# Top-128 routing on 128 partitions: one search for places per four rounds, ScalarE copying the searched states, and later weight loads behind the first gather

## The chip, the core and the metric

One core of a Trainium2 chip. Its engines are TensorE (PE), VectorE (DVE), ScalarE (ACT), GpSimd (POOL) and SyncE (SP, which here only issues DMAs); each works through its own queue, and semaphores tie them together. The metric is the device time of one execution in microseconds, the median of several.

## What is computed

A hybrid encoder layer on 1024 tokens of 1024 channels in f32: a token mixer (gated linear attention and latent attention, merged by gates), then an expert-choice feed-forward layer. Only the second part matters here:

```python
def expert_choice_ffn(x, g_ffn, w_router, w_gate_e, w_up_e, w_down_e):
    B, S, D = x.shape
    cap = EC_CAPACITY * S // N_EXPERTS
    h = rmsnorm(x, g_ffn)
    aff = jax.nn.softmax((h @ w_router).astype(jnp.float32), axis=-1)
    vals, idx = lax.top_k(aff.transpose(0, 2, 1), cap)
    xe = jax.vmap(lambda hb, ib: hb[ib])(h, idx)
    a = jnp.einsum('becd,edf->becf', xe, w_gate_e)
    u = jnp.einsum('becd,edf->becf', xe, w_up_e)
    ye = jnp.einsum('becf,efd->becd', jax.nn.silu(a) * u, w_down_e)
    ye = ye * vals[..., None].astype(ye.dtype)
    ...
    out = jax.ops.segment_sum(ye.reshape(-1, D), flat, num_segments=B * S)
```

Each of the 16 experts picks its 128 tokens of highest affinity, runs them through three 1024x1024 matrices, and adds the weighted results to the rows of its tokens.

## The kernel before

All engines' programs are written out by hand, in the order in which each engine runs them. The token mixer ends at about 1331 us of the span. What follows:

**Softmax and store.** DVE makes the softmax of the router's logits in `aff` (128 tokens on partitions, 8 tiles, 16 experts; L2462 to L2469). Between its steps it scales the last tile of normalised rows in two halves (`last_scale`, L2403). The second half lets SyncE store that tile of `h2` and of the residual (L935, L936).

**Routing.** PE transposes `aff` in four steps to 32 partitions of 512 values in PSUM bank 0 (L1549): partition 2 x 16 stands for an expert and a half of the tokens. Each half row gives its own sorted top 128. DVE does that in `CAP // 8` = 16 rounds: `max` finds the eight largest values (L2477), `max_index` their places (L2478), `match_replace` writes -1 over them into the other of two buffers `affT` (L2480). Every step waits for the one before (`Steps.link`), except that the replacement does not wait for the search. ACT then copies the values in reverse order (L3100), DVE turns the places to f32, once in order and once reversed (L2482, L2483). PE transposes the four 32x128 tiles to 128 partitions (L1556) and DVE merges the two halves: the larger of the value at rank i of one half and rank 127 - i of the other, with its place, gives `val_c` and `idx_c` (L2488 to L2497). Meanwhile PE runs 44 transposes of the identity whose results nobody reads (`keep_running`, L1074).

**Gather.** POOL gathers the 128 rows of expert 0 from DRAM into `xe` (L1034), one gather per expert. PE transposes them (L1067), ACT and DVE make a high and a low part of them (L3061, L1651).

**Weights.** Each expert has 24 units of 128x1024 f32 (512 KB): 8 of the gate, 8 of up, 8 of down. SyncE loads them to a ring of 24 raw slots (`w_raw`, L949) after the stores of the rows have landed (L937 to L939). ACT makes the high part of a unit (`split`, L3048, w_hi, L3054), once the pair of units that it belongs to has landed, DVE the low part (L2501, w_lo, L1651); both parts go to rings of 8. PE multiplies with `three` matmuls per half of a unit, six per unit (L1078 to L1080). A raw slot is free again when DVE has made the low part.

**Order of the queues around the routing.** SyncE: 16 units (gate and up of expert 0), 8 units (gate of expert 1), then a wait for the first gather (`xe_in`, L956), then all other units, each behind its own wait for a free slot. ACT: exponentials, `split` of units 0 to 3 (L3097), the reversed copy of the values (L3100), the rows of expert 0, `split` of units 4 to 15 and so on. DVE: softmax, routing, low parts of units 0 to 3, the rows of expert 0, and so on.

Of the kernel before, what the change touches and what calls it, by code (L numbers as in the profile page):

```python
# [8 lines left out]
P = 128  # L9
# [3 lines left out]
U32 = mybir.dt.uint32  # L13
ALU = mybir.AluOpType
ACT = mybir.ActivationFunctionType
AX = mybir.AxisListType.X


S = 1024
D = 1024  # L20
NT = S // P
# [37 lines left out]


CREDIT = 1


SUMS = 7
# [138 lines left out]
def hybrid_layer(nc, x, positions, g_mix, w_in, gla_wa2_f, gla_ba_f, gla_wa2_b, gla_ba_b, gla_onorm,  # L203
# [27 lines left out]
    with ExitStack() as ctx:  # L231
        def sb_in(stack, name, shape, dt=F32):
            return stack.enter_context(nc.sbuf_tensor(name, shape, dt))
# [196 lines left out]
        with route_mem:  # L430
            w_raw = sb_in(route_mem, "w_raw", [P, RAW, UNIT])
            w_hi = sb_in(route_mem, "w_hi", [P, RING, UNIT], F32R)
            w_lo = sb_in(route_mem, "w_lo", [P, RING, UNIT], F32R)
            aff = sb_in(route_mem, "aff", [P, NT, NE])
            affT = sb_in(route_mem, "affT", [2 * NE, 2, S // 2])
            top_v = sb_in(route_mem, "top_v", [2 * NE, CAP])
            top_i = sb_in(route_mem, "top_i", [2 * NE, CAP], U32)
            top_f = sb_in(route_mem, "top_f", [2 * NE, CAP])
            top_rev = sb_in(route_mem, "top_rev", [2 * NE, 2, CAP])
            halves = sb_in(route_mem, "halves", [P, 8, NE])  # L440
            xe = sb_in(route_mem, "xe", [P, D])
            xeT_hi = sb_in(route_mem, "xeT_hi", [P, KD, CAP], F32R)
            xeT_lo = sb_in(route_mem, "xeT_lo", [P, KD, CAP], F32R)
            silu_g = sb_in(route_mem, "silu_g", [P, 2, HALF])
            act_r = sb_in(route_mem, "act_r", [P, 2, HALF])
            act_T_hi = sb_in(route_mem, "act_T_hi", [P, KD, CAP], F32R)
            act_T_lo = sb_in(route_mem, "act_T_lo", [P, KD, CAP], F32R)
            ye = sb_in(route_mem, "ye", [P, D])
            val_s = sb_in(route_mem, "val_s", [P, 1])


        tile_io = [sem(f"tile_io{t}") for t in range(NT)]
# [118 lines left out]
        top_tr = sem("top_tr")  # L571

        gate_io = Later(g_mix_in, 16)
        ckv_parts = Later(xn, NT)
        w_kv_parts = Later(ssq_x, NT)
        pair_in = Later(small_in, 16 * 10)
# [96 lines left out]
        def _(sp):  # L673
# [268 lines left out]
            def load_unit(e, unit, n, turn=0):  # L942

                m, k = unit
                if n >= FIRST:
                    sp.wait_ge(lo_ok, turn * UNITS + n - RAW + 1 + SPARE)
                w = {"g": w_gate_e, "u": w_up_e, "d": w_down_e}[m]
                src = w[bass.ds(e, 1)].rearrange("a (k p) f -> p (a k) f", p=P)[:, k, :]
                sp.dma_start(w_raw[:, n % RAW, :], src).then_inc(raw_in[n % RAW // 2], 16)  # L949

            sp.wait_ge(lg_mm, NT)
            for n in range(FIRST):
                load_unit(0, TURN[n], n)
            for k in range(KD):
                load_unit(1, TURN[k], FIRST + k)
            sp.wait_ge(xe_in, 16)  # L956
            with sp.Fori(0, NE - 2) as e:
                for u, unit in enumerate(TURN[KD:]):
                    load_unit(e if unit[0] == "d" else e + 1, unit, FIRST + KD + u, e)
# [104 lines left out]
        def _(pe):  # L1064
# [479 lines left out]
            rows_T(7, (1,))  # L1544
            logits(7)

            pe.wait_ge(soft, 6)
            for j in range(4):
                mm = pe.transpose(ps[0:2 * NE, 0, j * P:(j + 1) * P],  # L1549
                                  aff[:, 2 * j:2 * j + 2, :].rearrange("p a e -> p (a e)"), ident[:])  # L1550
            mm.then_inc(aff_tr, 1)

            pe.wait_ge(top_ok, 2)
            pe.wait_ge(top_rev_ok, 1)
            for j, src in enumerate((top_v[:], top_f[:], top_rev[:, 0, :], top_rev[:, 1, :])):
                mm = pe.transpose(ps[:, 2, 2 * NE * j:2 * NE * (j + 1)], src, ident[0:2 * NE, 0:2 * NE])  # L1556
            mm.then_inc(top_tr, 1)
            keep_running(5, 44)

# [84 lines left out]
        def _(dve):  # L1644
# [809 lines left out]
            ffn_mean(7)  # L2454


            dve.wait_ge(lg_mm, NT)
            dve.wait_ge(rstd, FFN_MEANS + NT)
            lg = ps[:, 7, 0:NT * NE].rearrange("p (a b e) -> p a b e", a=4, b=2)
# [6 lines left out]
            dve.wait_ge(soft_exp, 1)  # L2466
            s.link(dve.tensor_reduce(stat[:, 9, :], aff[:], AX, ALU.add))
            s.link(dve.reciprocal(stat[:, 10, :], stat[:, 9, :]))
            s.mark(dve.tensor_tensor(aff[:], aff[:], stat[:, 10, :].unsqueeze(2).broadcast_to((P, NT, NE)), ALU.mult))  # L2469


            last_scale(1)
            dve.wait_ge(aff_tr, 1)
            t = Steps(dve, affT_ok)
            for r in range(CAP // 8):
                src, v8 = affT[:, r % 2, :] if r else ps[0:2 * NE, 0, :], top_v[:, 8 * r:8 * r + 8]
                t.link(dve.max(v8, src))  # L2477
                t.mark(dve.max_index(top_i[:, 8 * r:8 * r + 8], v8, src))  # L2478
                if r + 1 < CAP // 8:
                    t.link(dve.match_replace(affT[:, (r + 1) % 2, :], v8, src, -1.0))  # L2480
            t.wait()
            dve.tensor_copy(top_rev[:, 1, ::-1], top_i[:]).then_inc(top_ok, 1)  # L2482
            dve.tensor_copy(top_f[:], top_i[:]).then_inc(top_ok, 1)  # L2483


            dve.wait_ge(top_tr, 1)
            at = ps[:, 2, 0:8 * NE].rearrange("p (a e) -> p a e", e=NE)
            t.link(dve.tensor_copy(halves[:, 5:8, :], at[:, 5:8, :]))  # L2488
# [73 lines left out]
        def _(act):  # L2562
# [533 lines left out]

            for n in range(4):  # L3097
                split(n)
            act.wait_ge(affT_ok, 3 * (CAP // 8) - 2)
            nc.scalar.activation(top_rev[:, 0, ::-1], top_v[:], ACT.Copy).then_inc(top_rev_ok, 1)  # L3100
            rows_in(0)
            for n in range(4, FIRST):
                split(n)
# [40 lines left out]
```

## Time and profile before

| | us |
|---|---|
| median of 3 runs (lowest to highest) | 1946.63 (1946.33 to 1947.75) |
| the profiled execution | 1945.29 |
| its span, first to last instruction | 1943.3 |
| PE busy in the span | 1881.8 (97%) |
| DVE busy | 1391.7 (72%) |
| ACT busy | 1049.3 (54%) |
| TensorE clock granted, mean | 0.987 |

The span is that of the profiled execution alone. An engine's busy time says how much it did, not what held up the end; for that the chain of work that ended last is read, and then the stretch in which an engine stands still. "Idle before, released by" tells what an engine waited for. Times in the rows are microseconds from the span's start unless marked ns.

### The profile page before, as it was taken

What the parts mean: (1) busy time and instruction counts of PE and PEld (TensorE: products, weight loads), DVE (VectorE), ACT (ScalarE), POOL (GpSimd) and SP (SyncE); (2) the same over time, 40 slices, a digit from 0 to 9 for tenths busy, and PEclk for the clock granted to TensorE, in tenths of its full rate; (3) what the DMA queues carried; (4) which work ended last, traced back from release to release, by engine and by line L of the source; (5) the groups of instructions that cost most, each with busy time, mean ns of one, the idle gap of its engine ahead of it and who ended that gap; (6) DMA issues with size and microseconds to landing.
All of it is one profiled execution on the core that took longest, in us unless ns stands there. A gap on an engine that the chain in (4) does not pass through costs nothing.

```text
span 1943.3 us, 27074 instructions
## 1 busy us (share of the span) xinstructions
PE 1881.8 (97%) x9428; PEld 1598.5 (82%) x9428; DVE 1391.7 (72%) x1955; ACT 1049.3 (54%) x1726; POOL 135.8 (7%) x147
## 2 busy tenths in 40 slices
PE   9999999999999999999999999994799999999997
PEld 8988888888878888888888888884688888888886
DVE  4478777778865656657765348546799898998986
ACT  6476666555552434344434223321577777877775
POOL 1021101001000000000000000000000101001010
PEclk9999999999999999999999999997899999999999
DMA  6110000000321202022444463535899999999992
GB/s 208 44 43 7 23 23 18 23 25 18 125 62 32 66 23 77 11 76 87 139 156 150 140 205 109 184 130 197 318 379 400 391 401 399 392 400 390 400 391 77
DMA packets 147481, 327.57 MB, mean 169 GB/s; under 512 B 18080, under 2 KB 72736, under 8 KB 147232
## 3 DMA queue, kind: packets, MB, share of 16 engines
q1 hardware_dynamic: 142640, 309.59, 43.1%
q0 software_dynamic: 4752, 16.78, 3.4%
q8 instruction: 57, 0.93, 0.2%
q14 instruction: 32, 0.26, 0.0%
HBM read 287.92 MB, written 38.40 MB: 168 GB/s over the span
## 4 chain that ended last, share of the span: by engine, by line
PE 91%; DVE 5%; ACT 2%; DMA 1%; issue 1%; POOL 1%; SPq 0%; DVEq 0%; ACTq 0%; POOLq 0%
PE ps L1078 24%; PE ps L1080 24%; PE ps L1079 24%; PE ps L1067 7%; PE ps L1165 3%; PE ps L1373 1%; PE ps L1204 1%; PE ps L1203 1%; PE ps L1385 1%; PE ps L1357 1%; PE ps L1527 1%; PE ps L1383 1%; DVE top_i L2478 1%; DVE top_v L2477 1%; DMA xs<-in_x 1%
## 5 line engine op out<-in xcount | busy, mean ns | idle before, releaser
L1651 DVE TENSOR_TENSOR w_lo<-w_raw,w_hi 128x1024 fp32r<-128x1024 f32 x384 | 442.5, 1218 | 54.1 <-ACT w_hi L3054 53.9
L3054 ACT ACTIVATE w_hi<-w_raw 128x1024 fp32r<-128x1024 f32 x384 | 370.8, 1053 | 12.4 <-DMA w_raw<-in_w_gate_e 12.1
L1078 PE MATMUL ps<-w_hi,xeT_hi 128*128 128x512 f32 x512 | 201.0, 393 | 1.9 <-DVE xeT_lo L1651 1.0
L1080 PE MATMUL ps<-w_hi,xeT_lo 128*128 128x512 f32 x512 | 199.6, 390 | 0.0
L1079 PE MATMUL ps<-w_lo,xeT_hi 128*128 128x512 f32 x512 | 199.3, 389 | 0.0
L1651 DVE TENSOR_TENSOR d_lo<-d_raw,d_hi 128x1024 fp32r<-128x1024 f32 (+1 forms) x66 | 67.1, 1027 | 123.1 <-ACT d_hi L2716 118.5
L1078 PE MATMUL ps<-hT_parts,d_hi 128*128 128x512 f32 x368 | 144.7, 393 | 0.0
L1080 PE MATMUL ps<-hT_parts,d_lo 128*128 128x512 f32 x368 | 143.4, 390 | 0.0
L1079 PE MATMUL ps<-hT_parts,d_hi 128*128 128x512 f32 x368 | 143.3, 389 | 0.0
L985 POOL TENSOR_TENSOR stat<-stat,minus_half 128x4 f32<-128x4 f32 (+3 forms) x56 | 54.3, 971 | 1177.7 <-DVE stat L1648 1177.6
L1886 DVE TENSOR_REDUCE row_max<-ps 128x1 f32<-128x1024 f32 x64 | 78.3, 1224 | 79.1 <-PE ps L1204 79.1
L2716 ACT ACTIVATE d_hi<-d_raw 128x1024 fp32r<-128x1024 f32 x42 | 44.6, 1061 | 134.6 <-PE ps L1080 73.8
L1078 PEld LDWEIGHTS ps<-w_hi,xeT_hi 128*128 128x128 f32 x512 | 96.1, 188 | 22.4 <-DVE w_lo L1651 1.3
L1078 PE MATMUL ps<-d_hi,hT_parts 128*128 128x512 f32 x288 | 112.6, 391 | 0.0
L1080 PEld LDWEIGHTS ps<-w_hi,xeT_lo 128*128 128x128 f32 x512 | 96.1, 188 | 20.0
L1080 PE MATMUL ps<-d_hi,hT_parts 128*128 128x512 f32 x288 | 112.1, 389 | 0.0
L1079 PE MATMUL ps<-d_lo,hT_parts 128*128 128x512 f32 x288 | 112.1, 389 | 0.0
L1079 PEld LDWEIGHTS ps<-w_lo,xeT_hi 128*128 128x128 f32 x512 | 96.2, 188 | 19.2
L1078 PE MATMUL ps<-w_hi,act_T_hi 128*128 128x512 f32 x256 | 101.0, 395 | 0.8 <-ACT ye L3077 0.8
L1079 PE MATMUL ps<-w_lo,act_T_hi 128*128 128x512 f32 x256 | 99.7, 389 | 0.0
L1080 PE MATMUL ps<-w_hi,act_T_lo 128*128 128x512 f32 x256 | 99.7, 389 | 0.0
L1651 DVE TENSOR_TENSOR pT_lo<-ps,pT_hi 128x512 fp32r<-128x512 f32 x128 | 82.0, 682 | 0.7 <-ACT pT_hi L2699 0.2
(436 smaller groups left out, 4343.7 us busy)
## 6 DMA issues: line engine op xcount, KB each, us to landing
w_raw<-in_w_gate_e SPq DMA_DIRECT2D x128, 512.0 KB, 6.9
w_raw<-in_w_up_e SPq DMA_DIRECT2D x128, 512.0 KB, 6.9
w_raw<-in_w_down_e SPq DMA_DIRECT2D x128, 512.0 KB, 5.8
d_raw<-in_w_in SPq DMA_DIRECT2D x80, 256.0 KB, 3.3
gates_T<-stage SPq DMA_DIRECT2D x16, 512.0 KB, 2.6
sg<-gates_T SPq DMA_DIRECT2D x16, 512.0 KB, 3.6
stage<-mla_out_T SPq DMA_DIRECT2D x12, 512.0 KB, 5.3
xs<-in_x SPq DMA_DIRECT2D x8, 512.0 KB, 12.4
```

Source lines behind the costliest of these rows:

```text
L985: pool.tensor_tensor(dst, dst, minus_half[:, 0:dst.shape[1]], ALU.pow).then_inc(done, 1)
L1067: ins = pe.transpose(ps[0:rows, bank, j * P:(j + 1) * P], src, ident[:])
L1078: pe.matmul(out_ap, a_hi, b_hi, start=start, stop=False)
L1079: pe.matmul(out_ap, a_hi, b_lo, start=False, stop=False)
L1080: return pe.matmul(out_ap, a_lo, b_hi, start=False, stop=stop)
L1165: mm = pe.matmul(out_ap, src[:, k, toks], w[:, k, :], start=k == 0, stop=k == kc - 1)
L1203: pe.matmul(bank, qr_T[:, q], kr_T[i % 2][:, cols], start=False, stop=False)
L1204: mm = pe.matmul(bank, qr_T[:, q], kr_lo[i % 2][:, cols], start=False, stop=True)
L1651: return dve.tensor_tensor(dst, whole, high.bitcast(F32), ALU.subtract)
L1886: dve.tensor_reduce(row_max[:, n:n + 1], ps[:, 2 * (n % 2):2 * (n % 2) + 2, :], mybir.AxisListType.XY, ALU.max, negate=True).then_inc(max_ ...
L2716: nc.scalar.activation(d_hi[:, n % 2, :], d_raw[:, n % 2, :], ACT.Copy).then_inc(d_hi_ok, 1)
L3054: nc.scalar.activation(w_hi[:, n % RING, :], w_raw[:, n % RAW, :], ACT.Copy).then_inc(hi_ok, 1)
```

## The change

The transposed affinities stand four times, one copy on each group of 32 partitions: DVE first copies `aff` fourfold into `seen[:, 1, :]`, and PE transposes that to all 128 partitions. `max` and `match_replace` work on 128 partitions, on four equal copies. The search no longer runs in each round. In round r ACT copies the state that `max` looked at from partition group r % 4 to the same group of `seen`, and its eight values to `seen_v`; after four rounds the four groups hold four successive states, and one `max_index` finds the places of all four rounds (`find`). The result is multiplied with a mask (`own`) so that each group keeps only its own round's places, and a matmul with `fold` sums the four groups. The replacement in round r >= 2 waits for ACT's copies of rounds 0 to r - 1. The values are copied in reverse by ACT as before, from partitions 0 to 31. On SyncE the wait for the first gather stands ahead of the eight loads for expert 1's gate instead of behind them.

```diff
@@ -59,6 +59,11 @@
 
 
 CREDIT = 1
+
+
+COPIES = P // (2 * NE)
+ROUNDS = CAP // 8
+CALLS = ROUNDS // COPIES
 
 
 SUMS = 7
@@ -432,11 +437,14 @@
             w_hi = sb_in(route_mem, "w_hi", [P, RING, UNIT], F32R)
             w_lo = sb_in(route_mem, "w_lo", [P, RING, UNIT], F32R)
             aff = sb_in(route_mem, "aff", [P, NT, NE])
-            affT = sb_in(route_mem, "affT", [2 * NE, 2, S // 2])
-            top_v = sb_in(route_mem, "top_v", [2 * NE, CAP])
-            top_i = sb_in(route_mem, "top_i", [2 * NE, CAP], U32)
-            top_f = sb_in(route_mem, "top_f", [2 * NE, CAP])
-            top_rev = sb_in(route_mem, "top_rev", [2 * NE, 2, CAP])
+            affT = sb_in(route_mem, "affT", [P, 2, S // 2])
+            top_v = sb_in(route_mem, "top_v", [P, CAP])
+            seen_v = sb_in(route_mem, "seen_v", [P, 2, 8])
+            top_i = sb_in(route_mem, "top_i", [P, CALLS, 8], U32)
+            fold = sb_in(route_mem, "fold", [P, 2 * NE])
+            own = sb_in(route_mem, "own", [P, CALLS, 3 * COPIES])
+            top_at = sb_in(route_mem, "top_at", [P, 2, CAP])
+            top_vr = sb_in(route_mem, "top_vr", [2 * NE, CAP])
             halves = sb_in(route_mem, "halves", [P, 8, NE])
             xe = sb_in(route_mem, "xe", [P, D])
             xeT_hi = sb_in(route_mem, "xeT_hi", [P, KD, CAP], F32R)
@@ -447,6 +455,7 @@
             val_s = sb_in(route_mem, "val_s", [P, 1])
+            seen = sb_in(route_mem, "seen", [P, 2, S // 2])
@@ -571,6 +580,10 @@
         top_tr = sem("top_tr")
 
         gate_io = Later(g_mix_in, 16)
+        max_r = Later(trig_arg, 2)
+        cut_r = Later(trig, 2)
+        seen_ok = Later(gate_hi_ok, NT)
+        find_ok = Later(v_hi_ok, 2 * MH)
         ckv_parts = Later(xn, NT)
         w_kv_parts = Later(ssq_x, NT)
         pair_in = Later(small_in, 16 * 10)
@@ -951,9 +964,9 @@
             sp.wait_ge(lg_mm, NT)
             for n in range(FIRST):
                 load_unit(0, TURN[n], n)
+            sp.wait_ge(xe_in, 16)
             for k in range(KD):
                 load_unit(1, TURN[k], FIRST + k)
-            sp.wait_ge(xe_in, 16)
             with sp.Fori(0, NE - 2) as e:
                 for u, unit in enumerate(TURN[KD:]):
                     load_unit(e if unit[0] == "d" else e + 1, unit, FIRST + KD + u, e)
@@ -1544,16 +1557,19 @@
             rows_T(7, (1,))
             logits(7)
 
-            pe.wait_ge(soft, 6)
+            pe.wait_ge(soft, 7)
             for j in range(4):
-                mm = pe.transpose(ps[0:2 * NE, 0, j * P:(j + 1) * P],
-                                  aff[:, 2 * j:2 * j + 2, :].rearrange("p a e -> p (a e)"), ident[:])
+                mm = pe.transpose(ps[:, 0, j * P:(j + 1) * P], seen[:, 1, j * P:(j + 1) * P], ident[:])
             mm.then_inc(aff_tr, 1)
 
             pe.wait_ge(top_ok, 2)
             pe.wait_ge(top_rev_ok, 1)
-            for j, src in enumerate((top_v[:], top_f[:], top_rev[:, 0, :], top_rev[:, 1, :])):
-                mm = pe.transpose(ps[:, 2, 2 * NE * j:2 * NE * (j + 1)], src, ident[0:2 * NE, 0:2 * NE])
+            for j, src in enumerate((top_v[0:2 * NE], top_at[:, 0, :], top_vr[:], top_at[:, 1, :])):
+                out = ps[:, 2, 2 * NE * j:2 * NE * (j + 1)]
+                if j % 2:
+                    mm = pe.matmul(out, src, fold[:], start=True, stop=True)
+                else:
+                    pe.transpose(out, src, ident[0:2 * NE, 0:2 * NE])
             mm.then_inc(top_tr, 1)
             keep_running(5, 44)
 
@@ -2454,6 +2470,9 @@
             ffn_mean(7)
 
 
+            dve.tensor_reduce(fold[:], ident[:].rearrange("p (g r) -> p r g", g=COPIES), AX, ALU.add)
+            dve.tensor_reduce(own[:, 0, 0:COPIES], ident[:].rearrange("p (g r) -> p g r", g=COPIES), AX, ALU.add)
+
             dve.wait_ge(lg_mm, NT)
             dve.wait_ge(rstd, FFN_MEANS + NT)
             lg = ps[:, 7, 0:NT * NE].rearrange("p (a b e) -> p a b e", a=4, b=2)
@@ -2466,23 +2485,44 @@
             dve.wait_ge(soft_exp, 1)
             s.link(dve.tensor_reduce(stat[:, 9, :], aff[:], AX, ALU.add))
             s.link(dve.reciprocal(stat[:, 10, :], stat[:, 9, :]))
-            s.mark(dve.tensor_tensor(aff[:], aff[:], stat[:, 10, :].unsqueeze(2).broadcast_to((P, NT, NE)), ALU.mult))
+            s.link(dve.tensor_tensor(aff[:], aff[:], stat[:, 10, :].unsqueeze(2).broadcast_to((P, NT, NE)), ALU.mult))
+            four = seen[:, 1, :].rearrange("p (j c r) -> p j c r", j=NT // 2, c=COPIES)
+            pairs = aff[:].rearrange("p (j a) e -> p j (a e)", a=2)
+            for t in (4, 5):
+                dve.wait_ge(tile_io[t], 32)
+            s.mark(dve.tensor_copy(four, pairs.unsqueeze(2).broadcast_to((P, NT // 2, COPIES, 2 * NE))))
 
 
             last_scale(1)
             dve.wait_ge(aff_tr, 1)
+
+            def find(c):
+                dve.wait_ge(seen_ok.sem, seen_ok.at(COPIES * (c + 1)))
+                dve.max_index(top_i[:, c, :], seen_v[:, c % 2, :], seen[:, c % 2, :]).then_inc(find_ok.sem, 1)
+
+            for r in range(ROUNDS):
+                src, v8 = affT[:, r % 2, :] if r else ps[:, 0, :], top_v[:, 8 * r:8 * r + 8]
+                if r:
+                    dve.wait_ge(cut_r.sem, cut_r.at(r))
+                dve.max(v8, src).then_inc(max_r.sem, 1)
+                if r and r % COPIES == 0:
+                    find(r // COPIES - 1)
+                if r + 1 < ROUNDS:
+                    dve.wait_ge(max_r.sem, max_r.at(r + 1))
+                    if r >= 2:
+                        dve.wait_ge(seen_ok.sem, seen_ok.at(r))
+                    dve.match_replace(affT[:, (r + 1) % 2, :], v8, src, -1.0).then_inc(cut_r.sem, 1)
+            find(CALLS - 1)
+            dve.wait_ge(find_ok.sem, find_ok.at(CALLS))
+            dve.tensor_tensor(top_at[:, 0, :].rearrange("p (c g v) -> p c g v", c=CALLS, g=COPIES),
+                              top_i[:].unsqueeze(2).broadcast_to((P, CALLS, COPIES, 8)),
+                              own[:, 0, 0:COPIES].unsqueeze(1).unsqueeze(3).broadcast_to((P, CALLS, COPIES, 8)),
+                              ALU.mult).then_inc(top_ok, 1)
+            dve.wait_ge(top_ok, 1)
+            dve.tensor_copy(top_at[:, 1, ::-1], top_at[:, 0, :]).then_inc(top_ok, 1)
+
+
             t = Steps(dve, affT_ok)
-            for r in range(CAP // 8):
-                src, v8 = affT[:, r % 2, :] if r else ps[0:2 * NE, 0, :], top_v[:, 8 * r:8 * r + 8]
-                t.link(dve.max(v8, src))
-                t.mark(dve.max_index(top_i[:, 8 * r:8 * r + 8], v8, src))
-                if r + 1 < CAP // 8:
-                    t.link(dve.match_replace(affT[:, (r + 1) % 2, :], v8, src, -1.0))
-            t.wait()
-            dve.tensor_copy(top_rev[:, 1, ::-1], top_i[:]).then_inc(top_ok, 1)
-            dve.tensor_copy(top_f[:], top_i[:]).then_inc(top_ok, 1)
-
-
             dve.wait_ge(top_tr, 1)
             at = ps[:, 2, 0:8 * NE].rearrange("p (a e) -> p a e", e=NE)
             t.link(dve.tensor_copy(halves[:, 5:8, :], at[:, 5:8, :]))
@@ -3096,8 +3136,16 @@
 
             for n in range(4):
                 split(n)
-            act.wait_ge(affT_ok, 3 * (CAP // 8) - 2)
-            nc.scalar.activation(top_rev[:, 0, ::-1], top_v[:], ACT.Copy).then_inc(top_rev_ok, 1)
+            for r in range(ROUNDS):
+                c, g = divmod(r, COPIES)
+                rows = slice(2 * NE * g, 2 * NE * (g + 1))
+                if c >= 2:
+                    act.wait_ge(find_ok.sem, find_ok.at(c - 1))
+                act.wait_ge(cut_r.sem, cut_r.at(max(r, 1)))
+                nc.scalar.activation(seen[rows, c % 2, :], affT[rows, r % 2, :] if r else ps[rows, 0, :], ACT.Copy)
+                act.wait_ge(max_r.sem, max_r.at(r + 1))
+                nc.scalar.activation(seen_v[rows, c % 2, :], top_v[rows, 8 * r:8 * r + 8], ACT.Copy).then_inc(seen_ok.sem, 1)
+            nc.scalar.activation(top_vr[:, ::-1], top_v[0:2 * NE], ACT.Copy).then_inc(top_rev_ok, 1)
             rows_in(0)
             for n in range(4, FIRST):
                 split(n)
```

## Rows read from the trace of the kernel before

**Rows 1.** the page, the chain that ended last, shares of the span by engine

```profile
PE 91%; DVE 5%; ACT 2%; DMA 1%; issue 1%; POOL 1%; SPq 0%; DVEq 0%; ACTq 0%; POOLq 0%
```

**Rows 2.** busy time by stretch; columns in the first line

```profile
core 0: us, PE busy (x) PEld busy (x) DVE busy (x) ACT busy (x) POOL busy (x), PEclk, DMA share, GB/s
1360.00:1370.00 10.00, 0.00 (x0) 0.00 (x0) 9.66 (x24) 0.31 (x1) 0.00 (x0) 0.50 1.03 410
1376.00:1380.00 4.00, 4.00 (x32) 3.91 (x30) 1.14 (x2) 0.25 (x1) 0.00 (x0) 0.83 0.38 129
1445.00:1480.00 35.00, 35.00 (x164) 29.16 (x163) 31.58 (x32) 27.61 (x32) 4.07 (x3) 1.00 1.03 395
```

**Rows 3.** the chain around the routing: start, us, what

```profile
1331.29 1.77 PE ps L1527 x16
...
1336.57 0.70 DVE top_v L2477
...
1370.80 0.63 PE ps L1556 x4
1371.43 7.84 PE ps L1074 x44
1379.27 0.45 PE ps L1067 x4
```

**Rows 4.** the timeline of DVE, one round of the search: start, us, what

```profile
1338.74 0.68 DVE L2477 MAX8 top_v<-affT 32x8 f32<-32x512 f32 x1
1339.45 0.08 DVE L2478 MATCH_VALUE_LOAD top_i<-top_v,affT 32x8 f32 x1
...
1340.13 0.06 DVE L2480 MATCH_VALUE_LOAD affT<-top_v,affT 32x8 f32 x1
...
1340.89 0.68 DVE L2477 MAX8 top_v<-affT 32x8 f32<-32x512 f32 x1
```

**Rows 5.** groups by shape, DVE and ACT: busy us, mean ns, idle before

```profile
L1850 DVE COPY qR<-qR 128x256 f32<-128x256 f32 x16 | 4.7, 293 | 0.6
L1908 DVE COPY obS<-ps 128x512 f32<-128x512 f32 x16 | 10.9, 683 | 4.4 <-PE ps L1080 4.4
L2835 ACT ACTIVATE near<-near 128x8 f32<-128x8 f32 x8 | 1.7, 209 | 22.3 <-DVE bT L2042 22.3
```

**Rows 6.** the timeline of ACT; in brackets idle before, and its releaser

```profile
1344.52 2.00 ACT L3054 ACTIVATE w_hi<-w_raw 128x1024 fp32r<-128x1024 f32 x2 [10.15 <-DMA w_raw<-in_w_gate_e]
1348.42 2.00 ACT L3054 ACTIVATE w_hi<-w_raw 128x1024 fp32r<-128x1024 f32 x2 [1.90 <-DMA w_raw<-in_w_gate_e]
1369.61 0.31 ACT L3100 ACTIVATE top_rev<-top_v 32x128 f32<-32x128 f32 x1 [19.19 <-DVE top_v L2477]
1379.75 1.08 ACT L3061 ACTIVATE xeT_hi<-ps 128x512 fp32r<-128x512 f32 x2 [9.83 <-PE ps L1067]
```

**Rows 7.** the timeline of SyncE's queue: start, us of issuing, what

```profile
1336.49 0.43 SPq L936 DMA_DIRECT2D layer_out<-carry  x1
1340.06 3.70 SPq L949 DMA_DIRECT2D w_raw<-in_w_gate_e  x8
...
1349.95 10.61 SPq L949 DMA_DIRECT2D w_raw<-in_w_gate_e  x8
1378.62 8.32 SPq L949 DMA_DIRECT2D w_raw<-in_w_up_e  x8
```

**Rows 8.** the timeline of DVE, ends of the softmax and of the search

```profile
1335.15 0.29 DVE L2469 TENSOR_TENSOR aff<-aff,stat 128x128 f32<-128x128 f32 x1
1335.36 0.74 DVE L2408 SCALAR_TENSOR_TENSOR h2b<-carry,stat,g_ffn_b 128x512 f32<-128x512 f32 x1
...
1370.40 0.22 DVE L2482 CAST top_rev<-top_i 32x128 f32<-32x128 uint32 x1
```

**Rows 9.** the timeline of POOL, the first gather

```profile
1372.69 2.14 POOL L1034 DMA_INDIRECT xe<-h_rows,idx_c  x1 [41.52 <-DVE val_c L2497]
```

**Rows 10.** waits of SyncE's queue, 1380 to 1943 us: total, times, longest

```profile
SPq L949 <- DVE w_lo L1651: 312.0, 355, 5.2
```

## The prediction

> **What bounds the kernel now.** I read the chain of work that ended last first. TensorE (PE) carries 91% of it and VectorE (DVE) 5% [rows 1]. Then the windows, to see where that 5% lies. In 1445 to 1480 us, as in every later stretch of the experts, PE is busy 35.00 of 35 us at clock 1.00; in 1360 to 1370 us PE runs nothing, DVE is busy 9.66 of 10 us and the DMA engines move 410 GB/s [rows 2]. So the experts are bound by PE, and the only place where this change can act is the routing stage: about 34 us in which PE stands still. What shortens or lengthens that stage moves everything behind it by the same amount.
>
> Its chain [rows 3]: after the four transposes of the affinities the first MAX8 starts at 1336.57. Sixteen rounds on DVE follow, and PE comes back at 1370.80 with four small transposes (0.63 us), then 44 filler transposes that hold the clock (`keep_running`, 7.84 us), then the transposes of the gathered rows at 1379.27.
>
> One round [rows 4]: MAX8 starts at 1338.74, the search (load of eight values, FIND_INDEX8) at 1339.45, the replacement at 1340.13, the next MAX8 at 1340.89. So 0.71 us for the maximum, 0.68 for the search, 0.76 for the replacement, 2.15 in all.
>
> **What the change removes.** Sixteen searches become four. A round without one is 0.71 + 0.76 = 1.47 us. All these operations have 512 elements per partition before and after; only the partitions grow from 32 to 128. A PSUM copy of 128x512 takes 683 ns [rows 5], a MAX8 of 32x512 0.68 us [rows 4], so I charge the extra partitions nothing. Twelve searches less are 12 x 0.68 = 8.2 us, if DVE can run freely.
>
> **What it adds: ScalarE (ACT) in every round.** Round r's source must be copied to `seen` before DVE overwrites it. The replacement of round r, from r = 2 on, waits for `seen_ok` to reach r. ACT needs per round one copy of 32x512 and one of 32x8. Two ACT copies of 512 elements take 1.08 us together [rows 6], so 0.49 us is one's pace if a single one takes 0.59; an ACT operation on 8 elements takes 209 ns [rows 5]. That is 0.7 us of ACT in a round of 1.47, so in steady running ACT is not the limit. The order of its queue is. The new loop stands behind `for n in range(4): split(n)`, and these four splits wait for the first weights. ACT does splits 0 and 1 at 1344.52, splits 2 and 3 from 1348.42 for 2.00 us, to 1350.42, each pair as its DMA lands [rows 6]. Before, nothing on DVE waited for ACT here: the reversed copy behind the splits was not due until 1369.61 [rows 6]. Now the replacement of round 2 is, and DVE would reach it by about 1340.7. Behind it on DVE stands the whole rest of the search, and behind that PE, the gather and the experts. DVE stands still for some 11 us.
>
> **When ACT is free.** The first weight load is issued at 1340.06, when the last store, issued at 1336.49, has landed [rows 7]. That store follows `last_scale(1)`, which starts at 1335.36, 0.21 us after the last product of the softmax, 0.29 us long, has started [rows 8]. Now the fourfold copy (`four`, 128x512, SBUF to SBUF) stands between them, with a wait: `last_scale(1)` starts at 1335.15 + 0.29 + 0.03 + d instead, 0.11 + d later, less some 0.08 in which one operation's start covers the end of the one before: 0.03 + d. For d: 293 ns for 256 elements SBUF to SBUF, 683 for 512 from PSUM [rows 5]. Going on from the first at two elements per ns gives 0.43; at the pace of the other, 0.68. The nearer row is the first, so d = 0.43 and the loads, and ACT with them, are 0.46 us late. (The Trainium skill, "VectorE: DVE Perf Modes", "What auto-detection actually checks", gives a copy the double rate when source and destination are in SBUF and their outermost dimensions are even, and does not ask about a broadcast in the middle, which none of the rows here has. By that rule d is 0.43; if a broadcast spoils it the time is 0.25 us more.)
>
> **From there to PE.** ACT is free at 1350.42 + 0.46 = 1350.88. Two rounds of copies are due: between 1.2 and 1.4 us, I take 1.30, plus 0.04 for the hand-over: DVE's replacement of round 2 starts at 1352.22. Then
> - twelve rounds of 1.47 up to the replacement of round 14: 17.64
> - three searches inside them: 3 x 0.68 = 2.04
> - the replacement of round 14 and the last MAX8: 0.76 + 0.71 = 1.47
> - ACT's copy of the last eight values with two hand-overs: 0.21 + 0.08 = 0.29
> - the last search: 0.75
> - the product with `own`, at 0.29 like the 128x128 product, and the reversed copy at 0.22 like the cast of before [rows 8], with three hand-overs of 0.04: 0.63
>
> 22.82 us in all: PE starts at 1375.04 instead of 1370.80, **4.24 us late**. The sum counts a second, already satisfied wait per round at nothing; bound 0 to 0.04 x 13 = 0.5 us.
>
> **On PE.** The wider affinity transposes and the two small sums for `fold` and `own` are hidden (the first by DVE's 11 us standstill, the sums by its idle time ahead of the softmax); without that cover they'd cost a few tenths. Two of the four last transposes become full matmuls with 128x128 weights. Sixteen f32 matmuls of 16 columns take 1.77 us at the full clock [rows 3], 0.11 each, so twice that at half clock, which 1360 to 1370 us shows; a small transpose takes some 0.1 there. I add 2 x 0.1 = 0.2 us, bounds 0 to 0.4. The 44 filler transposes stay. The first gather is issued at 1372.69 [rows 9]; SyncE, which waits for it, goes on at 1378.62 [rows 7], and the chain has PE at the filler until 1379.27 [rows 3]. So a faster gather gives nothing, and the filler's 7.84 us are kept. They hang on when the clock comes back to 2.4 GHz; sooner by a microsecond is worth 0.5 us, and there the gather stops it. I take zero, with -0.5 to +0.3.
>
> **The moved loads.** Eight units of expert 1's gate were issued at 1349.95 over 10.61 us, while DMA was otherwise free; now they go behind the first gather, and on SyncE's queue all `up` and `down` loads stand behind them [rows 7]. Gain: they no longer share the DMA engines with the gather. They hardly did: the engines run at 129 GB/s in 1376 to 1380 us [rows 2], and the filler covers the rest. Cost: 8 x 512 KB at 410 GB/s is 10.2 us of transfers put where DMA is wanted. But 16 units are in SBUF at the gather. PE runs six matmuls on a unit and 164 instructions in 35 us [rows 2], so at least 6 x 35/164 = 1.28 us a unit, 20 us of work. The `up` loads that follow the gather in the kernel before took 8.32 us to issue [rows 7]; at that pace all eight gate units have landed some 16 us after the gather. Later units slip by about 10 us, against a lead: SyncE waits 312 us in 355 waits for DVE to free raw slots [rows 10], so DMA keeps ahead of PE by nearly the ring's 24 units and would still have about 16. I charge nothing; if the cover were gone, up to 10.2 us.
>
> **Sum.** 4.24 + 0.2 = **+4.4 us**. The profiled execution took 1945.29 us (span 1943.3), so 1949.7 by itself; it lies 1.34 under the median of the runs. On the median 1946.63 that is **1951.0 us**. Bounds: +3.3 (searches that overlap, no extra on PE, the clock 0.5 sooner, ACT's copies at 1.2) to +5.5 (d = 0.68, second waits 0.5, PE +0.4, clock +0.3).
>
> **Rivals.**
> *B, DVE is not held (faster).* If ACT's copies of rounds 0 and 1 were done by 1340.7, the routing would run as meant. The affinities are ready 0.46 us later than before, so the first MAX8 is at 1337.0, the replacement of round 2 at 1337.0 + 0.71 + 2 x 1.47 = 1340.7, PE 22.8 us later, at 1363.5, 7.3 us sooner; with PE's 0.2 that is 1939.5 us. It decides at the landing of the first two pairs of weights: it needs them seven microseconds sooner, or ACT passing over waiting splits. Nothing here shows either. (The Trainium skill, "PSUM — Partial Sum Buffer", "Engine vs sequencer instructions", calls ScalarE's queue strict FIFO, which speaks against this rival.)
> *C, the moved loads starve PE (slower still).* The deciding point is the split of unit 16, about 20 us after the first gather, and after it the lead in the second expert. If the lead is used up, up to 10.2 us more: 1961. Against it: 16 units in SBUF and SyncE's waits for slots.
> *D, the same by size.* The same mechanism as forecast, ending at its lower bound, +3.3 to +3.9.
>
> **How the numbers follow.** About 0.2%, 3.9 us, is what a measurement of this kernel can tell from no change. Forecast's mechanism 0.84, of which above 3.9 us 0.66 and below it (D) 0.18; B 0.07; C 0.09. Slower 0.66 + 0.09 = 0.75, same 0.18, faster 0.07. The range takes the bounds and a few tenths for the median: 1949.2 to 1953.2; it leaves out B, C and a little.
>
> **What would show it.** In the profile after: DVE idle for about 11 us before a MATCH_REPLACE8, released by ACT's copy of eight values; ACT's splits 2 and 3 ending at about 1350.9 and its first `seen` copy right behind; rounds at 1.47 us afterwards; the small transposes at about 1375. Wrong would be: no such idle time (B); ACT waiting for `w_raw` in splits 16 and later, with PE idle (C); rounds well above 1.47, which would mean that 128 partitions or ACT's copies cost something.

## The result and the profile after

The kernel became slower: median 1954.58 us (1951.82 to 1955.27, 6 runs) against 1946.57 us (1946.14 to 1947.75), ratio 1.0038, 95% interval 1.0025 to 1.0051. The forecast was 1951.0 with a range up to 1953.2: the direction and the main mechanism held, the size did not. The same kernel run again in a later group gave 1952.97 against 1946.21 (11 and 27 runs), ratio 1.0024 [1.0015, 1.0033]; the medians are 8.0 and 6.8 us apart, the means 7.4 and 5.3. A single execution of either kernel differs from the next by several microseconds, and a part of this section is about that.

The profiled execution took 1955.27 us, span 1953.4 against 1943.3. VectorE (DVE), timeline; in brackets idle time before and who ended it:

```profile
1336.82 0.29 DVE L2488 TENSOR_TENSOR aff<-aff,stat 128x128 f32<-128x128 f32 x1
1337.14 0.43 DVE L2493 COPY seen<-aff 128x512 f32<-128x512 f32 x1
1337.48 0.74 DVE L2424 SCALAR_TENSOR_TENSOR h2b<-carry,stat,g_ffn_b 128x512 f32<-128x512 f32 x1
...
1341.82 0.69 DVE L2507 MAX8 top_v<-affT 128x8 f32<-128x512 f32 x1
1354.13 0.09 DVE L2514 MATCH_VALUE_LOAD affT<-top_v,affT 128x8 f32 x1 [11.61 <-ACT seen_v L3147]
...
1355.65 0.09 DVE L2514 MATCH_VALUE_LOAD affT<-top_v,affT 128x8 f32 x1
...
1376.79 0.23 DVE L2522 COPY top_at<-top_at 128x128 f32<-128x128 f32 x1
```

The line of 1354.13 is the forecast's: the replacement of round 2 stands still for 11.61 us and ScalarE's copy of eight values releases it. Before, no such wait was there and a round took 2.15 us [rows 4]; now it takes 1.52 (1354.13 to 1355.65). ScalarE (ACT), timeline:

```profile
1350.70 2.00 ACT L3094 ACTIVATE w_hi<-w_raw 128x1024 fp32r<-128x1024 f32 x2 [1.91 <-DMA w_raw<-in_w_gate_e]
1352.61 0.57 ACT L3145 ACTIVATE seen<-ps 32x512 f32<-32x512 f32 x1
1353.08 0.19 ACT L3147 ACTIVATE seen_v<-top_v 32x8 f32<-32x8 f32 x1
1353.30 0.63 ACT L3145 ACTIVATE seen<-affT 32x512 f32<-32x512 f32 x1
1353.84 0.19 ACT L3147 ACTIVATE seen_v<-top_v 32x8 f32<-32x8 f32 x1
```

The splits of units 2 and 3 wait for their DMA, end at 1352.70 (1350.42 before [rows 6]), and the copies of rounds 0 and 1 come right behind, 0.57 and 0.63 us each. ScalarE passed over nothing, as the Trainium skill says of its queue ("PSUM — Partial Sum Buffer", "Engine vs sequencer instructions"). TensorE (PE), timeline:

```profile
1377.07 0.31 PE L1572 MATMUL ps<-ident,top_v 32*128 32x32 f32 x1 [38.33 <-DVE top_at L2522]
1377.31 0.64 PE L1570 MATMUL ps<-fold,top_at 128*128 128x32 f32 x2
1377.87 0.31 PE L1572 MATMUL ps<-ident,top_vr 32*128 32x32 f32 x1
1378.11 0.64 PE L1570 MATMUL ps<-fold,top_at 128*128 128x32 f32 x2
1378.56 6.75 PE L1087 MATMUL ps<-ident 128*128 128x128 f32 x44
1387.04 1.09 PE L1080 MATMUL ps<-ident,xe 128*128 128x128 f32 x8 [1.73 <-DMA xe<-h_rows,idx_c]
1389.11 0.79 PE L1091 MATMUL ps<-w_hi,xeT_hi 128*128 128x512 f32 x1 [0.97 <-DVE xeT_lo L1667]
1389.70 0.63 PE L1092 MATMUL ps<-w_lo,xeT_hi 128*128 128x512 f32 x1
```

Three things differ from [rows 3]. Each matmul with `fold` is two instructions, and the four small operations take 1.69 us (chain of work: 1377.07 to 1378.76) instead of 0.63. The 44 filler transposes take 6.75 us, not 7.91 (the timeline's figure before; 7.84 in the chain), and end before the rows are there: PE waits 1.73 us for the gather. And the first expert matmuls take 0.63 us instead of 0.39; before, the second of them was

```profile
1381.46 0.39 PE L1079 MATMUL ps<-w_lo,xeT_hi 128*128 128x512 f32 x1
```

Busy time by stretch shows why; after PE busy (x), PEld, DVE, ACT and POOL comes the granted clock, then DMA share and GB/s:

```profile
1384.00:1385.00 1.00, 1.00 (x12) 1.00 (x10) 0.45 (x1) 0.00 (x0) 0.00 (x0) 1.00 0.88 352
1386.00:1387.00 1.00, 0.00 (x0) 0.00 (x0) 0.00 (x0) 0.00 (x0) 0.00 (x0) 1.00 0.00 0
1389.00:1390.00 1.00, 0.89 (x2) 0.80 (x3) 0.86 (x3) 1.00 (x2) 0.72 (x3) 0.50 1.03 406
1392.00:1393.00 1.00, 1.00 (x5) 0.81 (x4) 1.00 (x2) 1.00 (x2) 0.00 (x0) 0.79 1.00 397
```

The clock had come back to 2.4 GHz during the filler, PE had nothing to do in 1386 to 1387, and from 1389 on the clock is at 1.2 GHz again until 1392.5. The same happened in this execution far ahead of the change, at 546 us, behind a PE gap of 1.9 us that both kernels have (columns: PE busy, granted clock, DMA):

```profile
546.00:548.00 2.00, 2.00 (x6) 0.50 0.00 0
```

There it cost 1.6 us and has nothing to do with the change. SyncE's queue and POOL, timelines:

```profile
1342.19 3.71 SPq L962 DMA_DIRECT2D w_raw<-in_w_gate_e  x8
...
1387.02 3.74 SPq L962 DMA_DIRECT2D w_raw<-in_w_gate_e  x8
```

```profile
1380.01 2.14 POOL L1047 DMA_INDIRECT xe<-h_rows,idx_c  x1 [47.26 <-DVE val_c L2537]
...
1414.40 1.33 POOL L1047 DMA_INDIRECT xe<-h_rows,idx_c  x1 [24.65 <-PE ps L1080]
```

The third gather before:

```profile
1404.86 1.35 POOL L1034 DMA_INDIRECT xe<-h_rows,idx_c  x1 [23.09 <-PE ps L1067]
```

The first gather is issued 7.32 us later than before [rows 9], and seen landed by SyncE 7.01 us after that, where it took 5.93 [rows 7, 9]. Put together, how late each point is against the kernel before:

| point | before | after | late by |
|---|---|---|---|
| last product of the softmax | 1335.15 | 1336.82 | 1.67 (1.58 from 546 us) |
| first weight load issued | 1340.06 | 1342.19 | 2.13 |
| splits 0 to 3 done | 1350.42 | 1352.70 | 2.28 |
| small transposes start | 1370.80 | 1377.07 | 6.27 |
| small operations end | 1371.43 | 1378.76 | 7.33 |
| transposes of the gathered rows | 1379.11 | 1387.04 | 7.93 |
| first expert matmul | 1381.12 | 1389.11 | 7.99 |
| third gather issued | 1404.86 | 1414.40 | 9.54 |
| span | 1943.3 | 1953.4 | 10.1 |

### The profile page after: what moved, and what is told of

It is laid out like the page before. It is cut to its first block, busy times and chain, and to the rows that moved or that the text cites. A ratio compares the mean times of both kernels' runs of the same rounds, so it can differ in the third digit from the quotient of the medians.

```text
span 1953.4 us, 27112 instructions
## 1 busy us (share of the span) xinstructions
PE 1884.7 (96%) x9430; PEld 1599.8 (82%) x9430; DVE 1384.9 (71%) x1934; ACT 1062.3 (54%) x1758; POOL 135.8 (7%) x147
## 4 chain that ended last, share of the span: by engine, by line
PE 90%; DVE 4%; ACT 2%; DMA 2%; issue 1%; POOL 1%; SPq 0%; DVEq 0%; ACTq 0%; POOLq 0%
PE ps L1091 24%; PE ps L1093 24%; PE ps L1092 24%; PE ps L1080 7%; PE ps L1178 4%; PE ps L1386 1%; PE ps L1217 1%; PE ps L1216 1%; PE ps L1398 1%; PE ps L1370 1%; PE ps L1540 1%; PE ps L1396 1%; DMA xs<-in_x 1%; DVE affT L2514 0%; ACT w_hi L3094 0%
```

## The experiments

Each kernel runs beside the kernel before on the same chip; runs 1 to 4, 5 to 8 and 9 to 11 are three groups, each on a chip of its own. A "profiled" number is of a kernel's one profiled execution.

**1. The splits behind the rounds.** In the changed kernel:

```diff
-            for n in range(4):
-                split(n)
             for r in range(ROUNDS):
...
             nc.scalar.activation(top_vr[:, ::-1], top_v[0:2 * NE], ACT.Copy).then_inc(top_rev_ok, 1)
+            for n in range(4):
+                split(n)
```

> The changed kernel, but ScalarE makes the high parts of units 0 to 3 behind the sixteen rounds instead of ahead of them. Theory Q (ScalarE's queue holds VectorE): the idle time of 11.6 us ahead of the replacement of round 2 goes, the small transposes start some 11.6 us earlier than in the changed kernel (1377.07 there, of which 1.6 us is a half-clock stretch at 546 us in that execution), and the whole follows by 10 to 12 us: 1943 to 1945 us, faster than the kernel before. The four splits, 4 us, fit beside the gather. Rival W (the later weight loads are what costs): the routing ends earlier but the experts don't start or run sooner, 1951 us or more. Rival G (the gather, now in the middle of less DMA traffic or none, decides): between the two, 1947 to 1950.

Measured 1940.32 us (1940.06 to 1940.71) against 1946.47, ratio 0.9965 [0.9951, 0.998]: 6.2 us faster than before, and 12.9 faster than run 3 of the same group, which is the changed kernel but for the order of loads. The hold is gone (DVE's replacement of round 2 has no idle time before it) and the splits run beside the gather:

```profile
1341.25 0.09 DVE L2514 MATCH_VALUE_LOAD affT<-top_v,affT 128x8 f32 x1
```

```profile
1364.19 0.31 PE L1572 MATMUL ps<-ident,top_v 32*128 32x32 f32 x1 [26.75 <-DVE top_at L2522]
```

```profile
1362.99 3.88 ACT L3094 ACTIVATE w_hi<-w_raw 128x1024 fp32r<-128x1024 f32 x4
```

Theory Q holds, W and G fall, and the time is near the 1939.5 that the prediction's rival B gave for a DVE that is not held. The gain is larger than the 10 to 12 us expected. The profile has no half-clock stretch behind the gather, and the five runs lie within 0.7 us; whether the other four had none either is not shown.

**2. A longer filler.** `keep_running(5, 44)` becomes `keep_running(5, 64)` in the changed kernel.

> The changed kernel with 64 instead of 44 filler transposes behind the routing. Theory C (the filler ends 1.7 us before the gather has landed, PE stands still, and the clock falls to 1.2 GHz for the first expert matmuls): PE stays busy up to the gathered rows, the granted clock stays at 1.00 through the first matmuls, and 1.5 to 1.7 us are gained: about 1953.0 us. 20 more transposes are 2.2 us at full clock, so the filler may itself end up to 0.5 us late; net 1.0 to 1.7. Rival: the half-clock stretch comes whatever PE does, and the longer filler costs 0.4 us: 1954.5 to 1955.

Measured 1952.26 us (10 runs), ratio 1.0025 [1.0016, 1.0035]; profiled 1951.26.

```profile
1376.00 9.46 PE L1087 MATMUL ps<-ident 128*128 128x128 f32 x64
1385.30 1.04 PE L1080 MATMUL ps<-ident,xe 128*128 128x128 f32 x8
```

PE goes straight from the filler to the rows and the clock stays at 1.00. The time is 1.0 us under run 3 of the same group and 0.7 under the control of the next (1952.97), no more than the spread of the runs, so C is borne out by the profile and not by the time. Here the filler itself ends 1.1 us after SyncE has seen the gather (1384.21), so it takes back most of what it saves.

**3. The loads where they were**, in the changed kernel: the wait for the first gather behind the eight loads again.

```diff
-            sp.wait_ge(xe_in, 16)
             for k in range(KD):
                 load_unit(1, TURN[k], FIRST + k)
+            sp.wait_ge(xe_in, 16)
```

> The changed kernel with the eight loads of expert 1's gate ahead of the wait for the first gather again, as before. My theory: all 24 units have landed before the gather is issued, so nothing changes up to the experts; the turn of one expert may go from 34.49 back to 34.44 us, 0.7 us in all: 1953.5 to 1954.6. Rival W (late weights cost): several us gained, below 1951. Rival G (the loads disturb the gather): 1 us or more lost.

Measured 1953.21 us (8 runs), ratio 1.0032 [1.0021, 1.0042]: no difference from the changed kernel, as expected. But the turn of an expert stayed at 34.49 us, so its 0.05 us more than before are not the loads'.

**4. The loads alone**, the opposite edit in the kernel before.

> The kernel before with only the moved loads. My theory: the first gather and the filler stay as they are, the experts' turns go from 34.44 to at most 34.49 us: 1946.6 to 1947.4, no difference that can be told. Rival W: 1950 or more, and PE waits for w_lo or the splits for w_raw.

Measured 1945.31 us (10 runs), ratio 0.9993 [0.9984, 1.0003]: the same; rival W is out. Its profile is worth more than its time:

```profile
1371.03 6.31 PE L1074 MATMUL ps<-ident 128*128 128x128 f32 x44
1379.03 1.09 PE L1067 MATMUL ps<-ident,xe 128*128 128x128 f32 x8 [1.69 <-DMA xe<-h_rows,idx_c]
```

```profile
1381.00:1384.00 3.00, 2.90 (x7) 2.32 (x8) 2.86 (x4) 3.00 (x4) 0.70 (x3) 0.51 1.02 403
```

With the old routing, too, the clock can come back early, the filler end 1.69 us before the rows, and the first matmuls run at half clock. I had taken from the one profile of before that the filler covers the gather. It does so only when the clock comes back late. This run's loads are moved, though; the kernel before itself has one profile, without such a stretch. Its runs in this group spread from 1944.69 to 1951.21, so it too varies by more than one such stretch costs (1.6 us), though by what is not shown.

**5. The changed kernel again.**

> The changed kernel once more, unaltered, as the mark for the others of this group. Of its 8.0 us I now count as bound to happen: 4.7 us up to the small transposes, 1.1 us for them, 0.5 to 0.7 us in the experts' turns; as chance of one execution: the half-clock stretch of 3.4 us at 546 us (1.6 us, in the unchanged part), the one at 1389 us (1.6 us) and up to 1.2 us by which the first gather's last completion comes late. So its runs should spread from about 1951 to 1955.5 with a median near 1953, and the profile should show at most some of these three.

Measured 1952.97 us (1948.22 to 1954.77, 11 runs). The spread is wider than expected, downwards by 3 us. Its profile (1954.77) has the stretch behind the gather and one at 13 us instead of 546; SyncE saw the gather after 5.82 us.

**6. Only two splits behind.** As 1, but units 0 and 1 stay ahead.

> The changed kernel with only units 2 and 3 split behind the rounds; units 0 and 1 stay ahead. Theory Q (VectorE is held until ScalarE is through with the splits ahead of the rounds): the first pair lands 3.9 us before the second, so VectorE's idle time ahead of the replacement of round 2 falls from 11.6 to about 7.7 us, and the total falls by 3.9 us against the control: about 1949. Rival: the hold is one lump set by something else than the splits (the loads, the stores): then it stays at 11.6 us or goes wholly, as in the run with all four behind.

Measured 1949.28 us (10 runs), ratio 1.0011 [1.0002, 1.002], 3.7 us under the control. DVE:

```profile
1349.06 0.09 DVE L2514 MATCH_VALUE_LOAD affT<-top_v,affT 128x8 f32 x1 [7.68 <-ACT seen_v L3147]
```

11.61 us with four splits ahead, 7.68 with two, none with none: the hold is exactly the time until ScalarE is through with the splits ahead of the rounds.

**7. `fold` in fp32r.** In the changed kernel both operands of the two matmuls get another type (and the reduction that fills `fold` is allowed to write it):

```diff
-            fold = sb_in(route_mem, "fold", [P, 2 * NE])
+            fold = sb_in(route_mem, "fold", [P, 2 * NE], F32R)
-            top_at = sb_in(route_mem, "top_at", [P, 2, CAP])
+            top_at = sb_in(route_mem, "top_at", [P, 2, CAP], F32R)
```

> The changed kernel with top_at and fold in fp32r instead of f32 (whole numbers below 512, which the high parts carry exactly). Theory F (a full f32 matmul runs as two passes of 0.28 us each at half clock, and that is where the step of 0.2 us became 1.1): each matmul is one pass, the four small operations take about 0.9 instead of 1.7 us, up to 0.8 us gained, which the other two chances of a run can hide. Rival: the time is the weights' load of 128 columns at half clock, which stays: 1.4 us or more for the four.

Measured 1951.15 us (10 runs), ratio 1.0017 [1.0008, 1.0027], 1.8 us under the control (1.1 by means), inside the spread of both. What the term itself gives is read from the profile:

```profile
1375.58 0.40 PE L1570 MATMUL ps<-fold,top_at 128*128 128x32 f32 x1
1375.90 0.31 PE L1572 MATMUL ps<-ident,top_vr 32*128 32x32 f32 x1
1376.14 0.40 PE L1570 MATMUL ps<-fold,top_at 128*128 128x32 f32 x1
```

One instruction per matmul instead of two, the four operations in 1.20 us (1375.34 to 1376.54 in the chain): 0.49 less. Of the 1.06 us, then, half is the second instruction of each matmul and half stays. The rival puts that half down to the load of the 128x128 weights at half clock; no run separates it from the matmul itself. The 1.20 us lie between F (0.9) and its rival (1.4 or more), a little nearer the rival. In this profile the filler (7.62 us) reaches the rows, and the clock stays up.

**8. All mended.** Splits behind the rounds, `fold` in fp32r, the transposes of the values ahead of the wait for the places, filler from round 12 on and a longer one behind:

```diff
-            pe.wait_ge(top_ok, 2)
+            pe.wait_ge(cut_r.sem, cut_r.at(12))
+            keep_running(5, 40)
             pe.wait_ge(top_rev_ok, 1)
-            for j, src in enumerate((top_v[0:2 * NE], top_at[:, 0, :], top_vr[:], top_at[:, 1, :])):
+            for j, src in ((0, top_v[0:2 * NE]), (2, top_vr[:]), (1, top_at[:, 0, :]), (3, top_at[:, 1, :])):
...
+                    pe.wait_ge(top_ok, (j + 1) // 2)
...
-            keep_running(5, 44)
+            keep_running(5, 74)
```

> All that the runs point to in one: the four splits behind the rounds, fold in fp32r, the two transposes of the values ahead of the wait for the places, 40 filler transposes from round 12 on, so that the clock is back at 2.4 GHz before the small transposes, and 74 instead of 44 behind them, up to the gather's landing. Against the run with the splits alone (1940.3 us): the small operations end 1.2 to 1.4 us earlier, the gather follows, and PE is at full clock when the rows come: 1938.5 to 1939.5 us. If the filler were too long for the gather it would be the bound itself, 1940 or more.

Measured 1939.82 us (1938.86 to 1940.45, 5 runs), ratio 0.9956 [0.9943, 0.997].

```profile
1364.28 0.24 PE L1574 MATMUL ps<-ident,top_v 32*128 32x32 f32 x1
...
1365.07 0.55 PE L1572 MATMUL ps<-fold,top_at 128*128 128x32 f32 x2 [0.48 <-DVE top_at L2520]
1365.47 8.30 PE L1087 MATMUL ps<-ident 128*128 128x128 f32 x74
1373.60 1.04 PE L1080 MATMUL ps<-ident,xe 128*128 128x128 f32 x8
```

Only 0.5 us better than run 1. This profile has a half-clock stretch at 546 us and that of run 1 has none, and still the first expert matmul comes 0.2 us earlier (1375.62 against 1375.83). The small operations behind DVE's last step are down to 0.55 us, but SyncE had seen the gather at 1372.31 and PE was at its filler until 1373.6: the filler had become the bound.

**9. Only the filler**, in the changed kernel: the lines with `cut_r`, 40 and 74 of run 8, nothing else.

> The changed kernel, its splits and fold as they are, with 40 filler transposes from round 12 on and 74 instead of 44 behind the small operations. Only PE's clock and its cover are changed. Theory C (clock): the small operations run at full clock and take 0.9 instead of 1.7 us, PE never stands still between them and the rows, there is no half-clock stretch at the first expert matmuls. Against the control (median 1952.97, profiled span 1952.8 with such a stretch) 1.5 to 2.5 us gained: 1950.5 to 1951.5. Rival: the clock falls where it likes, independent of what PE does, and the filler's length costs what the shorter operations give: 1952.5 to 1953.5.

Measured 1951.73 us (11 runs), ratio 1.0028 [1.0019, 1.0038]; 1.2 us under the control, but that ran in another group; against the kernel before of its own group it is 5.7 us slower, by medians and by means, where the control was 6.8 and 5.3 slower. A gain in time is not shown. The small operations take 1.03 us at full clock (1376.33 to 1377.36 in the chain) and there is no half-clock stretch behind the gather; again the filler is about a microsecond too long (SyncE 1384.01, rows 1385.30). Kept busy up to the rows, PE keeps its clock behind the gather: so it is in this profile and in those of runs 2, 7, 8 and 11. The reverse, that the clock falls when PE stands still there, is not a rule, as run 10 shows.

**10. All mended, loads back.** Run 8 with the order of loads of before.

> The run with all mended, but with the eight loads of expert 1's gate ahead of the first gather again. There the gather is issued at 1366.9, while 24 units at 400 GB/s from 1342 on take until about 1373.5. Theory G: the gather shares the DMA engines with the last five units or so and lands 1 to 4 us later: 1941 to 1944 against 1939.8. Rival: it is no slower than without them, and the change of order was for nothing here too.

Measured 1942.31 us (11 runs), ratio 0.9979 [0.997, 0.9988]: 2.5 us slower than run 8.

```profile
1364.00:1368.00 4.00, 4.00 (x38) 4.00 (x39) 3.71 (x9) 2.52 (x3) 2.14 (x1) 1.00 1.02 405
```

```profile
1373.99 1.09 PE L1080 MATMUL ps<-ident,xe 128*128 128x128 f32 x8 [1.73 <-DMA xe<-h_rows,idx_c]
...
1376.40 0.40 PE L1092 MATMUL ps<-w_lo,xeT_hi 128*128 128x512 f32 x1
```

The gather is issued at 1365.37 into 405 GB/s of weight loads and takes 8.58 us; in run 11, without them, it takes 5.58. Theory G holds here: the moved loads are worth 2.5 us (3.2 against run 11, of the same group but with the shorter filler), but only once the routing is early enough to meet them. In the changed kernel it was not, and run 3 found nothing. PE's wait for the gather, 1.73 us, is as long as in the changed kernel's profile, and here the clock did not fall: the matmuls take 0.40 us.

**11. All mended, 62 instead of 74 filler transposes.**

> All mended with 62 instead of 74 filler transposes behind the small operations: in that run's profile SyncE saw the gather landed at 1372.31 and PE was at its filler until 1373.77. Twelve transposes are 1.3 us at full clock. If the filler is the bound, 1.0 to 1.3 us are gained, about 1938.7; if the gather is late in an execution, PE waits up to a microsecond and the clock may fall, and the gain is 0 to 0.5.

Measured 1939.13 us (1937.11 to 1940.18, 5 runs), ratio 0.9958 [0.9944, 0.9972], the fastest kernel of the study: 7.0 us (0.4%) under the kernel before of its group, and 13.8 under run 5, the changed kernel in the group ahead of it. Against run 8 it is 0.7 us, inside the spread of both.

## Why the forecast was wrong, and where it was right

- **The hold of DVE by ScalarE's queue** (which rival B denies): right, shown by runs 1 and 6. Forecast some 11 us, measured 11.61.
- **When ACT is free**: d was taken as 0.43 and the fourfold copy took 0.43, in spite of its broadcast; the Trainium skill's rule ("VectorE: DVE Perf Modes", "What auto-detection actually checks") and the trace agree. `last_scale(1)` came 0.45 us late net of the 1.67 at the softmax, forecast 0.46.
- **From there to PE**: forecast 4.24 us late, measured 6.27 - 1.58 = 4.69. ScalarE's two rounds and the hand-over took 1.43 us instead of 1.34, the rest of the chain 22.94 instead of 22.82, the second pair of weights 0.15 more, the softmax 0.09. A round is 1.52 instead of 1.47 (the load of eight values takes 0.09 us now, it took 0.06), a search inside the rounds 0.52 instead of 0.68: two errors that nearly cancel.
- **On PE, the two matmuls**: the first failing step. I priced them at +0.2 us, at most 0.4, by the spacing of full-clock matmuls of 16 columns. They cost 1.06: two instructions each, 0.28 us apiece at half clock. The row that I used has sixteen instructions for eight matmuls (`logits` runs KD = 8 for a tile), so the pace for one matmul was 0.22 us at full clock and not 0.11, twice what I read.
- **On PE, filler, gather and clock**: the step that failed outright. "A faster gather gives nothing, and the filler's 7.84 us are kept" was read off one execution. In the profile after, the filler took 6.75 us because the clock came back sooner, the gather took 7.01 instead of 5.93, PE stood still for 1.73 us and the clock fell. Instead of my -0.5 to +0.3: 0.6 us to the rows' transposes, 0.06 to the first matmul and 1.55 of half-clock matmuls, 2.2 in all. Run 4 shows the same with the old routing and is no slower than the kernel before, so this reads as a chance of an execution and not as a cost of the change; how often either kernel meets it is not shown. My range had no room for it, and none for the 1.6 us at 546.
- **The bounds**: the terms named for the upper one add up to +5.7, not +5.5 (4.24 + 0.25 + 0.5 + 0.4 + 0.3), and the range's top, 1953.2, stands 1.1 us above 1946.63 + 5.5 and not "a few tenths". Neither slip changes the verdict: 1954.58 lies beyond all of them.
- **The moved loads at nothing**: right for the time (runs 3 and 4). The reason given, that they hardly shared the DMA engines with the gather, was right for this kernel; run 10 shows the price when they do.
- **The turn of an expert**, 34.49 us instead of 34.44, 0.7 us over the span, was not in the forecast. It does not follow the change: in the profiles it is 34.44 before and in runs 2 and 7, 34.49 after and in runs 1, 3 to 6 and 8 to 11. What sets it is open.

By these steps the change itself costs 4.69 + 1.06 = 5.75 us; the profile's other 4.4 are 1.58 at 546 us, 2.2 around the gather and 0.7 in the turns, less rounding. The measured means, +7.4 and +5.3, lie around the 5.75; the medians, +8.0 and +6.8, lie above it. With the two matmuls right the forecast would have been 1951.9, still 2.7 us short. That such stretches make up the rest in the unprofiled runs too is likely from this profile, and not shown.

## What to carry to other kernels

Before one engine is given a step in another's loop, read what stands ahead of it in its own queue, and what that waits for: four splits of 1 us each, waiting for a DMA, held a loop for 11.6 us, and moving them behind it turned +7 us into -6. A saving upstream moves the collisions downstream: the later loads were worthless until the routing was fast, and then worth 2.5 us. Where a profile shows one thing covering another by half a microsecond, that is one execution's luck; ask what each of the two depends on (here the moment at which the clock comes back) and put the other outcome into the range.

## What was not expected of the hardware

The gather's landing varied with something that no instruction of the kernel shows. The DMA records of an execution hold, besides the gather's 128 row packets and 16 completion packets of 4 bytes, one 16 KB packet of the instruction queue that takes 0.9 to 1.3 us. Times in us; of the completions the end, of the instruction packet start and end:

```
execution          gather issued   last two completions   instruction packet
before             1372.69         1377.79  1377.80       1377.74 to 1378.62
after              1380.01         1385.09  1385.83       1384.92 to 1385.82
1 splits behind    1367.13         1372.19  1372.97       1371.64 to 1372.53
2 filler 64        1377.44         1382.56  1383.45       1382.12 to 1383.01
3 loads back       1381.43         1386.50  1387.77       1386.44 to 1387.33
4 loads only       1372.36         1377.52  1378.24       1376.92 to 1377.81
7 fold in fp32r    1377.80         1382.85  1382.89       1382.46 to 1383.34
```

In five of these the last completion stands 0.7 to 1.3 us apart from the others, each time at the end of the instruction packet or 0.4 us behind it. Before, and in run 7, the packet ran at the same time and did no harm. In the other six executions it came earlier, and the last completion stands at most 0.4 us apart. That the packet holds the completion back was not tested, since no kernel here moves it, and stays a reading of the records.

The clock: PE gaps of 1.0 to 1.9 us are followed by a stretch at 1.2 GHz in some executions and not in others. Behind the gather it fell in the profile after (gap 1.73 us) and in runs 4, 5 and 6 (1.69, 1.04, 1.32), and stayed up in runs 1, 3 and 10 (1.10, 1.34, 1.73). At 546 us, behind the same gap of 1.9 us, it fell in the profile after and in runs 3, 8 and 11, and not before. So the length of the gap does not decide it, and which it will be could not be told from the kernel.
